# First products of a hybrid decoder block: key, q and gate 0 run k step by k step, from interleaved loads

### Which function is being tuned?

```python
xn = rmsnorm(h, norm1_g[l])                       # scale of each row: 1/sqrt(mean(x^2) + eps)
proj = jnp.einsum('bsd,de->bse', xn, w_in[l])
q = proj[..., OFF_Q:OFF_K].reshape(B, S, GLA_HEADS, GLA_DK) * (GLA_DK ** -0.5)
k = proj[..., OFF_K:OFF_V].reshape(B, S, GLA_HEADS, GLA_DK)
v = proj[..., OFF_V:OFF_G].reshape(B, S, GLA_HEADS, GLA_DV)
g = proj[..., OFF_G:OFF_A]
z = proj[..., OFF_A:OFF_C]
...
c_in = proj[..., OFF_C:OFF_C + CONV_CH]
c_gate = proj[..., OFF_C + CONV_CH:D_IN]
u = c_in * jax.nn.sigmoid(c_gate)
```

### Which lines change?

- The raw weights of the first three units (q 0, q 1, gate 0) are laid out by the host k step by k step, in one tensor `first_w`, and loaded in six parts, each behind the part of `first` with the same k steps: twelve loads. The parts hold the k steps 0, 1, 2, 3, 4 to 5, 6 to 7 (before: 0, 1, 2 to 3, 4 to 5, 6, 7).
- ScalarE makes the high parts of the key weights and of these three units, part by part; VectorE makes their low parts, which GpSimd did for most key parts and for gate 0. VectorE also makes gate 1's.
- TensorE runs, for each k step, the key product and then those of q 0, q 1 and gate 0. In the last part (k 6 and 7) the q units go first, then key, then gate 0. Behind k step 0 stand eight transposes whose result is not used.
- The root of the own rows' mean square is Ln and Exp on ScalarE, in place of an add and a power on GpSimd.
- Input 0's weights are loaded between the two own tiles. Gate 1's high part moves behind the diagonals and the scaled keys on ScalarE, its low part behind the broadcast's copy on VectorE.
- Input 0, gate 1 and input 1 run all products with high weights first, then those with low weights.
- Semaphore counts are shifted to match, since units 0 to 2 no longer count in the ring.

Left out of the diff below are the new semaphores' declarations, hunks that only shift a semaphore's count, and the host's layout of `first_w`.

```diff
--- before.py
+++ after.py
...
@@ -72,15 +72,17 @@
               + [("g", HEADS - 1)] + [("out", k) for k in OUT_ORDER] + [("up", i) for i in range(FF)]
               + [("down", i) for i in range(FF)])
 UNIT_AT = {name: u for u, name in enumerate(UNIT_NAMES)}
-STORED = [n for n in UNIT_NAMES if n[0] != "v_again"]
+STORED = [n for n in UNIT_NAMES[3:] if n[0] != "v_again"]
 STORED_AT = {name: u for u, name in enumerate(STORED)}
 NU = len(UNIT_NAMES)
 RING = 3
 XN_RAW = 4
-PART_AT = (0, 1, 2, 4, 6, 7, 8)
+PART_AT = (0, 1, 2, 3, 4, 6, 8)
 PARTS = len(PART_AT) - 1
 KX = KZ + XO
-B_WARM, WARM_UPS = 1, 16
+FIRST_C = RING * P
+B_WARM, WARM_UPS, B_FILL = 1, 16, 4
+FILL_AFTER = {0: 8}
 EXP_LN = "natural_log_exp_and_others"
 
 
...
@@ -416,6 +419,15 @@
         g1_first = first_raw[:, 0:KT]
         first_k = first_raw[:, KT:].rearrange("p (k c) -> p k c", c=KX)
         kz_raw, xo_raw = first_k[:, :, 0:KZ], first_k[:, :, KZ:KX]
+        first_w_raw = w_raw[:, :, :].rearrange("p r d -> p (r d)")
+
+        def first_w_parts(i):
+
+            k = slice(PART_AT[i] * FIRST_C, PART_AT[i + 1] * FIRST_C)
+            raw = first_w_raw[:, k].rearrange("p (k u c) -> p u k c", u=RING, c=P)
+            c = slice(PART_AT[i] * P, PART_AT[i + 1] * P)
+            return (raw, *(w[:, :, c].rearrange("p u (k c) -> p u k c", c=P) for w in (w_hi, w_lo)),
+                    w_hi[:, :, c].bitcast(F32).rearrange("p u (k c) -> p u k c", c=P))
 
         def part(i):
 
...
@@ -449,8 +461,11 @@
         def _(sp):
             def load_unit(u):
 
-                if u >= RING:
-                    sp.wait_ge(w_lo_ok[u % RING], u // RING)
+                if u < 2 * RING:
+                    last = ((u - RING + 1) * D_MODEL - 1) // FIRST_C
+                    sp.wait_ge(first_w_lo, part_of(last) + 1)
+                else:
+                    sp.wait_ge(w_lo_ok[u % RING], u // RING - 1)
                 name, i = UNIT_NAMES[u]
                 src = w_units[STORED_AT["v" if name == "v_again" else name, i]]
                 sp.dma_start(w_raw[:, u % RING, :], src).then_inc(w_ld[u % RING], 16)
...
@@ -476,13 +491,14 @@
             for i in range(PARTS):
                 c = slice(KT + PART_AT[i] * KX if i > 0 else 0, KT + PART_AT[i + 1] * KX)
                 sp.dma_start(first_raw[:, c], first[:, c]).then_inc(first_ld[i], 16)
-            for u in range(RING):
-                load_unit(u)
+                c = slice(PART_AT[i] * FIRST_C, PART_AT[i + 1] * FIRST_C)
+                sp.dma_start(first_w_raw[:, c], first_w[:, c]).then_inc(first_w_ld[i], 16)
             for t in range(TT):
                 sp.dma_start(own_nat[:, t, :], x_nat[NP + t]).then_inc(own_ld[t], 16)
+                if t == 0:
+                    load_unit(RING)
             sp.dma_start(halo_nat[0:HALO, :], x_nat[NP - 1, P - HALO:P, :]).then_inc(own_ld[TT], 16)
-            for u in range(RING, RING + 2):
-                load_unit(u)
+            load_unit(RING + 1)
             sp.dma_start(w_up_raw[0:Z_ROWS, :], w_up_rows).then_inc(consts_ld, 16)
             sp.dma_start(const_cols[:, :], columns).then_inc(consts_ld, 16)
             first_g = UNIT_AT["g", 0]
...
@@ -589,12 +605,6 @@
             mk(nc.gpsimd.memset(mean_dv[:, :], 1.0 / DV))
             mk(nc.gpsimd.memset(lvl_mask[:, :, :], 1.0))
 
-            for i in range(PARTS - 1):
-                pool.wait_ge(okz_hi, i + 1)
-                c = part(i)
-                nc.gpsimd.tensor_tensor(own_kz_lo[:, c, :], kz_raw[:, c, :], own_kz_hi[:, c, :].bitcast(F32),
-                                        ALU.subtract).then_inc(okz_lo, 1)
-
             def level_masks(side):
 
                 pool.wait_ge(made, n_made[0])
...
@@ -682,10 +688,16 @@
             def w_high(name, i):
                 u = UNIT_AT[name, i]
                 slot = u % RING
-                act.wait_ge(w_ld[slot], 16 * (u // RING + 1))
+                act.wait_ge(w_ld[slot], 16 * (u // RING))
                 if u >= RING:
                     act.wait_ge(w_used, u - RING + 1)
                 nc.scalar.activation(w_hi[:, slot, :], w_raw[:, slot, :], ACT.Copy).then_inc(w_hi_ok, 1)
+
+            def root(rms, sums, eps, log, done):
+
+                nc.scalar.activation(rms, sums, ACT.Ln, bias=eps).then_inc(log[0], 1)
+                act.wait_ge(*log)
+                nc.scalar.activation(rms, rms, ACT.Exp, scale=-0.5).then_inc(done, 1)
 
             def own_square(t):
                 act.wait_ge(own_ld[t], 16)
...
@@ -785,27 +797,31 @@
 
             nc.scalar.preload_act_table_set(EXP_LN)
 
-            for k in range(KT):
-                act.wait_ge(first_ld[part_of(k)], 16)
-                nc.scalar.activation(xo_hi[:, k, :], xo_raw[:, k, :], ACT.Identity,
-                                     scale=g1_first[:, k:k + 1]).then_inc(xo_hi_ok, 1)
-            w_high("q", 0)
-            w_high("q", 1)
-            w_high("gate", 0)
+            for i in range(PARTS):
+                act.wait_ge(first_ld[i], 16)
+                nc.scalar.activation(own_kz_hi[:, part(i), :], kz_raw[:, part(i), :], ACT.Copy).then_inc(okz_hi, 1)
+                for k in range(PART_AT[i], PART_AT[i + 1]):
+                    nc.scalar.activation(xo_hi[:, k, :], xo_raw[:, k, :], ACT.Identity,
+                                         scale=g1_first[:, k:k + 1]).then_inc(xo_hi_ok, 1)
+                raw, high, _, _ = first_w_parts(i)
+                act.wait_ge(first_w_ld[i], 16)
+                nc.scalar.activation(high, raw, ACT.Copy).then_inc(first_w_hi, 1)
             act.wait_ge(made, MADE_EARLY)
-            for t in range(TT):
-                own_square(t)
+            own_square(0)
             w_high("in", 0)
+            own_square(1)
             own_square(TT)
-            w_high("gate", 1)
-
+            act.wait_ge(own_sq, TT + 1)
+            root(rstd_own[:, :], ssq_own[:, :], eps_col[:, :], (own_ln, 1), own_rs)
             act.wait_ge(own_rs, 1)
+
             for t in range(TT + 1):
                 nc.scalar.activation(diag[:, t, :], ident[:, :], ACT.Copy, scale=rstd_own[:, t:t + 1]).then_inc(diag_ok, 1)
             for t in range(TT):
                 act.wait_ge(oz_ok, t + 1)
                 nc.scalar.activation(k_nat[:, t, :], acc[:, B_KZ[t], 0:KEY], ACT.Identity,
                                      scale=rstd_own[:, t:t + 1]).then_inc(knat_ok, 1)
+            w_high("gate", 1)
             act.wait_ge(consts_ld, 16 * 2)
             nc.scalar.activation(w_up[0:Z_ROWS, :], w_up_raw[0:Z_ROWS, :], ACT.Copy).then_inc(wup_hi, 1)
             for t in range(TT):
...
@@ -1527,6 +1544,18 @@
                     c = slice(XO - width, XO)
                     ins = three_products(nc, acc[:, bank, at:at + width], hi[:, cols(k)], lo[:, cols(k)],
                                          xo_hi[:, k, c], xo_lo[:, k, c], k == 0, k == KT - 1)
+                ins.then_inc(w_used, 1)
+
+            def conv_in_high_first(name, j, out_):
+
+                hi, lo = w_parts(name, j)
+                pe.wait_ge(w_hi_ok, UNIT_AT[name, j] - RING + 1)
+                for k in range(KT):
+                    nc.tensor.matmul(out_, hi[:, cols(k)], xo_hi[:, k, :], start=(k == 0), stop=False)
+                    nc.tensor.matmul(out_, hi[:, cols(k)], xo_lo[:, k, :], start=False, stop=False)
+                weights(name, j)
+                for k in range(KT):
+                    ins = nc.tensor.matmul(out_, lo[:, cols(k)], xo_hi[:, k, :], start=False, stop=(k == KT - 1))
                 ins.then_inc(w_used, 1)
 
             def conv_in(name, j):
...
@@ -1647,12 +1676,9 @@
             pe.wait_ge(made, MADE_EARLY)
             for n in range(WARM_UPS):
                 nc.tensor.transpose(acc[:, B_WARM + n // 4, cols(n % 4)], ident[:, :], ident[:, :])
-            for k in range(KT):
-                if part_of(k) < PARTS - 1:
-                    pe.wait_ge(okz_lo, part_of(k) + 1)
-                else:
-                    pe.wait_ge(okz_last, 1)
+            def first_kz(k):
                 pe.wait_ge(xo_lo_ok, k + 1)
+                pe.wait_ge(okz_lo, part_of(k) + 1)
                 for t in range(TT):
                     c = slice(HALO + t * P, HALO + (t + 1) * P)
                     ins = three_products(nc, acc[:, B_KZ[t], 0:KZ], xo_hi[:, k, c], xo_lo[:, k, c],
...
@@ -1660,21 +1686,37 @@
                     if k == KT - 1:
                         ins.then_inc(okz_pe, 1)
 
-            hi, lo = w_parts("q", 0)
-            own = slice(HALO, XO)
-            pe.wait_ge(w_hi_ok, UNIT_AT["q", 0] + 1)
-            for k in range(KT):
-                nc.tensor.matmul(acc[:, B_Q, 0:OWN], hi[:, cols(k)], xo_hi[:, k, own], start=(k == 0), stop=False)
-                nc.tensor.matmul(acc[:, B_Q, 0:OWN], hi[:, cols(k)], xo_lo[:, k, own], start=False, stop=False)
-            weights("q", 0)
-            for k in range(KT):
-                ins = nc.tensor.matmul(acc[:, B_Q, 0:OWN], lo[:, cols(k)], xo_hi[:, k, own], start=False,
```

(88 more changed lines are left out.)

### Where does the old version spend its time?

The page is one execution under the profiler, slowest core; times in us unless marked ns, Lnnn a source line. Parts: engine busy times, 40 slices in busy tenths (PEclk is TensorE's granted clock), DMA queues, the critical chain, the costliest instruction groups (busy, mean ns, idle before and its releaser), DMA issues.

```text
span 407.1 us, 6575 instructions; the slowest of 8 cores (405.6 to 407.1 us)
## 1 busy us (share of the span) xinstructions
PE 391.8 (96%) x2322; PEld 341.0 (84%) x2322; DVE 271.3 (67%) x562; ACT 264.5 (65%) x448; POOL 175.2 (43%) x146
## 2 busy tenths in 40 slices
PE   5899999999999999999998999999999999999993
PEld 5899988888798989988787988888888888888872
DVE  2826999797899999887467776777667323322324
ACT  3566879889888874489354867777777433443334
POOL 4496372578788888200002424322242242224224
PEclk9699999999999999999999999999999999999998
DMA  7973697344545511537643486466655655666522
GB/s 186 321 219 118 193 300 237 132 157 154 157 155 158 155 54 52 155 105 255 212 149 110 146 276 198 156 188 208 187 186 186 200 188 167 201 204 201 166 99 104
DMA packets 20186, 71.17 MB, mean 175 GB/s; under 512 B 2249, under 2 KB 2458, under 8 KB 20154
## 3 DMA queue, kind: packets, MB, share of 16 engines
q1 hardware_dynamic: 20154, 70.75, 55.7%
HBM read 69.69 MB, written 1.05 MB: 174 GB/s over the span
## 4 chain that ended last, share of the span: by engine, by line
PE 80%; DVE 9%; ACT 6%; issue 2%; DMA 2%; SPq 0%; POOLq 0%; POOL 0%; ACTq 0%; DVEq 0%
PE acc L112 18%; PE acc L113 17%; PE acc L114 17%; PE acc L1913 14%; PE acc L1915 7%; DMA first_raw<-first 2%; DVE w_lo L1062 2%; DVE acc L1050 1%; ACT w_hi L688 1%; PE acc L1897 1%; ACT junk L743 1%; PE acc L1821 1%; PE acc L1820 1%; ACT xn_hi L733 1%; DVE acc L1219 1%
## 5 line engine op out<-in xcount | busy, mean ns | idle before, releaser
L688 ACT ACTIVATE w_hi<-w_raw 128x1024 fp32r<-128x1024 f32 x94 | 99.0, 1056 | 60.6 <-PE acc L114 51.8
L1062 DVE TENSOR_TENSOR w_lo<-w_raw,w_hi 128x1024 fp32r<-128x1024 f32 x65 | 81.7, 1262 | 69.7 <-ACT w_hi L688 68.8
L535 POOL TENSOR_TENSOR w_lo<-w_raw,w_hi 128x1024 fp32r<-128x1024 f32 x29 | 71.5, 2467 | 130.3 <-ACT w_hi L688 130.3
L1913 PE MATMUL acc<-hT,w_hi 128*128 128x512 f32 x240 | 84.8, 399 | 0.0
L1915 PE MATMUL acc<-hT,w_lo 128*128 128x256 f32 x240 | 67.4, 281 | 0.0
L1913 PEld LDWEIGHTS acc<-hT,w_hi 128*128 128x128 f32 x240 | 45.1, 188 | 11.2
L1050 DVE SCALAR_TENSOR_TENSOR acc<-u_sb,const_cols,acc 128x256 f32<-128x256 f32 x116 | 50.7, 481 | 0.0
L112 PE MATMUL acc<-w_hi,ff_hi 128*128 128x512 f32 x128 | 49.9, 390 | 0.0
L113 PE MATMUL acc<-w_lo,ff_hi 128*128 128x512 f32 x128 | 49.8, 389 | 0.0
L114 PE MATMUL acc<-w_hi,ff_lo 128*128 128x512 f32 x128 | 49.8, 389 | 0.0
L1915 PEld LDWEIGHTS acc<-hT,w_lo 128*128 128x128 f32 x240 | 45.3, 189 | 0.0
(11 more groups left out here) (256 smaller groups left out, 856.9 us busy)
## 6 DMA issues: line engine op xcount, KB each, us to landing
w_raw<-w_units SPq DMA_DIRECT2D x94, 512.0 KB, 4.7
xt_raw<-x_tr SPq DMA_DIRECT2D x14, 512.0 KB, 4.0
xn_raw<-x_nat SPq DMA_DIRECT2D x14, 512.0 KB, 4.5
first_raw<-first SPq DMA_DIRECT2D x2, 560.0 KB, 8.4
own_nat<-x_nat SPq DMA_DIRECT2D x2, 512.0 KB, 14.0
h_sb<-x_nat SPq DMA_DIRECT2D x2, 512.0 KB, 8.3
out<-hn SPq DMA_DIRECT2D x4, 256.0 KB, 2.3
first_raw<-first SPq DMA_DIRECT2D x3, 280.0 KB, 9.6
```

Of the source, the lines that this page charges most:

```text
L535: nc.gpsimd.tensor_tensor(w_lo[:, slot, :], w_raw[:, slot, :], w_hi[:, slot, :].bitcast(F32), ALU.subtract).then_inc(w_lo_ok[slot], 1)
L688: nc.scalar.activation(w_hi[:, slot, :], w_raw[:, slot, :], ACT.Copy).then_inc(w_hi_ok, 1)
L1062: nc.vector.tensor_tensor(w_lo[:, slot, :], w_raw[:, slot, :], w_hi[:, slot, :].bitcast(F32), ALU.subtract).then_inc(w_lo_ok[slot], 1)
L1913: nc.tensor.matmul(acc[:, B_UP[i % 4], :], hi[:, cols(k)], hT[:, k, :, :], start=(k == 0), stop=False, skip_group_check=True)
```

### What were the times without the change?

| | us |
|---|---|
| time before, median of 3 runs (lowest, highest) | 408.55 (408.34, 408.9) |
| profiled execution, its own time | 408.9 |
| its span on the slowest core (all cores 405.6 to 407.1) | 407.1 |
| TensorE matmul busy | 391.8 (96%) |
| VectorE busy | 271.3 (67%) |
| ScalarE busy | 264.5 (65%) |
| GpSimd busy | 175.2 (43%) |

### What happened to the run time?

The kernel needs nearly the same time, 0.27% more.

| | before | changed |
|---|---|---|
| first chip, median (lowest) | 408.79 us (408.34) | 410.0 us (409.25) |
| ratio, 95% interval | | 1.0027 [1.0016, 1.0038] |
| another chip, later: ratio | | 1.0014 [0.9997, 1.0031] |
| profiled execution: its own time | 408.9 | 409.55 |
| its span on the slowest core (all cores) | 407.1 (405.6 to 407.1) | 407.6 (405.2 to 407.6) |

The change was forecast to win 2.3 us and made the kernel slower by 1.2 us, 0.27%; on a second chip the difference was about half of that and within its interval.

A forecast was written before the change was run, and what follows sets the result against it. Where the change acts, the kernel was taken as bound first by arriving data, then by TensorE. At most 4.3 us won by gate 0's end, less 2 us for lost clock: 408.55 - 2.3 = 406.2 us, between 404.2 and 408.4.

The forecast's parts named there:

- Time won at the start lasts, because TensorE hardly waits later: Behind the 3.5 us wait and half-clock stretch at the start, TensorE hardly waits, so time won should last to the end.
- 2 us go for clock lost in short waits: Start to gate 0: 2 us taken off the gain for clock lost again between parts, above all before the last four steps.
- not 4.3: End of gate 0: at 23.5 us instead of near 27.8, a gain of 4.3 us at most.
- the net of that term, 2.3 us: Gain at gate 0's end, at most 4.3 us, less 2 us for lost clock: 2.3 us off the kernel's time.
- The diagonals cost little: Behind input 0: diagonals need own rows and two ScalarE steps; TensorE asks near 28 us, so they cost little.
- clock at half throughout, 413 us: Start: 120 matmuls at 232 ns, gate 0 ends at 33 us, kernel about 413; chance of slower in all 0.10.

The follow-up runs named there:

- both edits: Changed kernel, GpSimd's gate 2 low part waiting for VectorE's input 1 one, own rows loaded and squared before input 0; ratio to before 1.0002 [0.9986, 1.0018].

### Why was the prediction wrong?

**Main cause.** The change wins 2.33 us of TensorE's time by the end of gate 0, on the mean over the eight cores, and TensorE gives 2.3 us back in four waits for other engines between there and 46 us. The largest comes from a collision of VectorE and GpSimd at 34 us. VectorE's subtraction for input 1's low weights takes 3.43 us instead of 1.21 on each of the eight cores, because GpSimd began its own subtraction, for gate 2, 0.05 us earlier and VectorE stood until GpSimd was done: GpSimd's instruction ended at 34.42 + 2.40 = 36.82 us and VectorE's at 37.90, 1.1 us later. TensorE needs these low weights, waits 0.69 to 0.76 us for them on every core, and has lost 0.99 us there with the slower restart. With one wait that makes GpSimd start second, and nothing else changed, that loss was 0.01 us, TensorE reached the products for v 0.93 us sooner on the mean of eight cores, the mean core span fell by 0.73 us and the ratio to before went from 1.0014 [0.9997, 1.0031] to 0.9994 [0.9983, 1.0005] on the same chip. The kernel before with gate 1's low part moved to VectorE, and gate 1's products in the other order for it, met the same collision (3.2 to 3.3 us) and was 1.1% slower, more than the collision costs here, since its products needed the low weights at once and stood for 2.3 to 2.7 us.

**Why it comes now.** In the kernel before, VectorE began at 34.32 us and GpSimd at 35.21, so VectorE went first and only GpSimd was a little longer (2.60 instead of 2.40). The change puts gate 1's low part, 1.22 us, on VectorE ahead of input 1's, and ScalarE delivers gate 2's high part, which GpSimd waits for, at 34.34 us instead of 35.13, so GpSimd wins by 0.05 us. The Trainium skill, "SBUF — State Buffer", section "SBUF: two separate sides", describes this as an exclusive lock on a port pair that the two engines share: an instruction of VectorE with two inputs in SBUF and one of GpSimd that reads SBUF exclude each other, and whichever starts first keeps it for its whole length. By that rule the trace agrees: 0.05 us of lead cost the other engine the full 2.2 us, and where VectorE went first it lost nothing (1.21 us).

**"Time won at the start lasts, because TensorE hardly waits later": this step failed.** That TensorE hardly waited in the profile before held for the pace it had there. Coming 2.33 us sooner, it finds work of the other engines unfinished. Means over the cores of what it loses, with what it waits for there:

| between | lost, us | what TensorE waits for |
|---|---|---|
| input 0 and the broadcast | 0.59 | the diagonals, 0 to 1.53 us by core |
| broadcast and decay logits | 0.22 | gate 1's high part, which the change moved behind the diagonals |
| in input 1 | 0.99 | its low part, the collision |
| at gate 3 | 0.48 | its low part, on GpSimd |

What is left is 0.03 us at the products for v, and 0.1 us in the mean core span. These losses are read from the traces; only the third was taken away by an experiment that put none of its size in its place.

The scan of the log decays on VectorE is delayed as well: from the broadcast to the scan it takes 8.63 to 8.84 us instead of 7.28, and 7.27 to 7.56 with GpSimd held back wherever the clock stayed full. But the traces show no wait of TensorE for it up to 60 us, and holding GpSimd back brought the scan 1.30 us forward, TensorE 0.93 and the end only 0.7. So the collision reaches the end through TensorE's wait for the low weights, and not through the scan.

**"2 us go for clock lost in short waits": failed, the other way.** The granted clock was 1.00 in every window of the first 40 us. On the slowest core the waits between parts were 0.34 to 0.8 us each, and 37 matmuls ran from 10 to 15 us where 15 had run at a clock of 0.55. Gate 0 still gained only 2.8 us on the slowest core, not 4.3, since the last weights came later than taken: their high part started at 19.04 us instead of 18.25, and the last thirty matmuls took 3.8 us instead of 3.4. On the mean core it gained 2.33, because the forecast read the kernel before on its slowest core, and the others had less to win: from 10 to 15 us their clock was 0.50 to 1.00. So the net of that term, 2.3 us, was what happened at that place, by luck and for a wrong reason.

**"The diagonals cost little": missed on the cores that set the time.** On the slowest core TensorE waited 1.5 us for them, on another 1.4, on the rest 0 to 0.55. On the slowest core the own rows' second tile was there only at 25.68 us, against 23.7 to 24.5 on the others; on the second of the two it was the halo, at 26.50; before, with no weight unit between the own loads, the second tile had been there at 21.4 to 22.0 on all. The root itself was not the cause: Ln and Exp on ScalarE took from 28.11 to 28.64 us, add and power on GpSimd had taken from 25.80 to 26.93. Loading the rows first, as before, took this wait away and put one of up to 1.4 to 1.7 us for input 0's weights in its place; the broadcast came 1.0 us later on the mean. So lateness of some data is left in either order, and the load order alone doesn't explain why the kernel is slower.

**The rival "clock at half throughout, 413 us"** did not happen in the changed kernel. A part of it is real: in a run with GpSimd held back, a core that waited 1.92 us for its diagonals then had a clock of 0.50 for 2 us and more, and lost what it had won.

**What stays open.** The mean core is about as fast as before (406.2 against 406.3 us in the two profiled executions on the first chip, 405.67 against 405.67 over undisturbed ones on the other); the kernel is slower, on the first chip clear of noise, since its time is that of the slowest core, and the cores lie further apart: on the second chip the slowest core is 1.3 us above the mean with the change and 0.9 before. Late own rows and a late gate 3 make such cores in the profiles, and both edits together brought the slowest core to 1.1 us above the mean, but no experiment removed the spread, and why the first chip shows 0.27% and the other 0.14% was not settled. On the first chip the mean core was 406.6 us over seven executions of the changed kernel; for the kernel before only one execution there has its cores on record. Without the collision the mean core is 0.73 us faster than before, but the kernel's ratio, 0.9994 [0.9983, 1.0005], is not clear of 1. No run took away the waits for the diagonals, for gate 1's high part or at gate 3 without making another.

### What carries over to other kernels?

A list of waits holds for the pace at which it was taken: before you count time won early as won at the end, ask for each thing the bottleneck engine takes later when it would have been ready. When work ahead of a point gets faster, look at the pairs of VectorE and GpSimd instructions behind it that read two inputs from SBUF: who starts first decides who stands, and a shift of a tenth of a microsecond can turn 1.2 us into 3.4. Where both engines have such work at once, order them by a wait so that the one that the bottleneck needs sooner starts first. Test a path to the end by moving it: here a scan on VectorE seemed to set the end in two kernels, until one edit moved it by 1.3 us and the end by 0.7. On several cores, look at the slowest: a load moved behind another can leave the mean as it was and still move the time.

### What did the runs show of the hardware that was not expected?

- VectorE's subtraction on 128x1024 took 1.21 us alone and 3.43 us when GpSimd's of 2.40 us had started 0.05 us ahead: it waited for the whole of it. With leads of 0.24, 0.73 and 1.23 us it took 3.19, 2.75 and 2.27 us, so that lead and length add up to 3.43 to 3.50 us each time: VectorE ended about 1.1 us behind GpSimd whenever it had started. The Trainium skill's page named above states the rule; the lengths are the traces'.
- With twelve alternating loads and matmuls between them the granted clock stayed at 1.00 through waits of up to 1.06 us between the parts, and once through one of 1.53 us behind them. Elsewhere a wait of 1.92 us and one of 1.57 us were followed by 0.50, and one of 2.7 us by 1.00. So the length of the wait alone does not sort these cases.
- The same collision cost 0.7 us of waiting on TensorE where the products with high weights came first, and 2.3 to 2.7 us where they needed the low part at once.
